# A row's load and the first value weights' split reordered, and ScalarE's part of a unit's split put behind the exponent

**Trace summary.** One profiled execution on the slowest core, in us unless ns is written; L12 is line 12 of the kernel. 1 busy time (PEld: TensorE's weight loads), 2 busy tenths in 40 slices (PEclk: granted clock), 3 DMA queues, 4 the chain that ended last, 5 costly groups with the idle time before them and its releaser, 6 DMA issues.

```text
span 1444.8 us, 20122 instructions
## 1 busy us (share of the span) xinstructions
PE 1409.8 (98%) x7714; PEld 1183.1 (82%) x7714; DVE 904.2 (63%) x1422; ACT 501.3 (35%) x730; POOL 77.1 (5%) x148
## 2 busy tenths in 40 slices
PE   4999999999999999999999999999999999999997
PEld 2787888888888888888888888888888888888897
DVE  6644655556777787876565676664555666674456
ACT  5223422234555443444222342122351323332233
POOL 0001111001100000000000101000000000010000
PEclk9999999999999999999999999999999999999998
DMA  9995567556711333324666666333333233366354
GB/s 385 408 385 216 176 220 245 179 171 202 234 46 59 103 117 116 116 73 148 205 191 197 192 187 195 118 96 102 92 98 101 89 98 92 96 199 190 104 145 172
DMA packets 65099, 236.87 MB, mean 164 GB/s; under 512 B 7232, under 2 KB 8128, under 8 KB 63744
## 3 DMA queue, kind: packets, MB, share of 16 engines
q1 hardware_dynamic: 43344, 157.83, 33.1%
q0 software_dynamic: 19712, 72.03, 15.8%
q10 hardware_dynamic: 1968, 5.95, 1.2%
HBM read 231.59 MB, written 4.19 MB: 163 GB/s over the span
## 4 chain that ended last, share of the span: by engine, by line
PE 88%; DVE 5%; DMA 4%; issue 1%; ACT 1%; SPq 1%; POOL 0%; DVEq 0%; POOLq 0%; ACTq 0%
PE ps L1385 86%; DMA modchunk<-in_modb 2%; PE ps L1613 2%; DMA kvmem<-in_ctxT 1%; DVE w_lo L798 1%; DVE modchunk L805 1%; SPq L358 0%; DVE stat L1065 0%; DMA cond_row<-in_cond 0%; DVE pooled L1346 0%; DVE tmp L917 0%; DVE kvmem L981 0%; DVE pt_lo L1104 0%; DVE main L921 0%; ACT w_hi L437 0%
## 5 line engine op out<-in xcount | busy, mean ns | idle before, releaser
L1385 PE MATMUL ps<-h_hi,w_hi 128*128 128x512 f32 (+1 forms) x1664 | 643.2, 387 | 2.0 <-DVE h_lo L872 1.2
L1385 PE MATMUL ps<-h_hi,w_lo 128*128 128x512 f32 (+1 forms) x1664 | 634.7, 381 | 0.0
L1385 PE MATMUL ps<-h_lo,w_hi 128*128 128x512 f32 (+1 forms) x1664 | 634.2, 381 | 0.0
L798 DVE TENSOR_TENSOR w_lo<-raw,w_hi 128x1024 fp32r<-128x1024 f32 x216 | 264.3, 1224 | 360.8 <-ACT w_hi L437 360.1
L437 ACT CAST w_hi<-raw 128x1024 fp32r<-128x1024 f32 x216 | 226.6, 1049 | 647.7 <-PE ps L1385 647.6
L1385 PEld LDWEIGHTS ps<-h_hi,w_hi 128*128 128x128 f32 x1664 | 312.9, 188 | 64.8 <-issue 6.2
L1385 PEld LDWEIGHTS ps<-h_hi,w_lo 128*128 128x128 f32 x1664 | 312.8, 188 | 60.8
L1385 PEld LDWEIGHTS ps<-h_lo,w_hi 128*128 128x128 f32 x1664 | 313.2, 188 | 57.3 <-issue 0.2
L805 DVE CUSTOM_DVE_ANT_0 modchunk<-modchunk,cond_row 128x1024 f32<-128x1024 f32 x128 | 154.7, 1219 | 19.8 <-DMA modchunk<-in_modb 19.6
L392 POOL DMA_DIRECT2D modchunk<-in_modb x128 | 67.6, 528 | 1144.2 <-DVE modacc L805 1118.9
L641 ACT CAST pt_hi<-ps 128x512 fp32r<-128x512 f32 (+1 forms) x48 | 30.7, 639 | 124.1 <-PE ps L1613 124.1
(11 more groups left out here) (206 smaller groups left out, 1342.1 us busy)
## 6 DMA issues: line engine op xcount, KB each, us to landing
raw<-in_weights SPq DMA_DIRECT2D x216, 512.0 KB, 3.6
modchunk<-in_modb POOLq DMA_DIRECT2D x128, 512.0 KB, 4.6
raw<-in_mod SPq DMA_DIRECT2D x32, 512.0 KB, 8.8
modchunk<-in_mod SPq DMA_DIRECT2D x16, 512.0 KB, 7.4
cond_row<-in_mod SPq DMA_DIRECT2D x16, 512.0 KB, 9.1
main<-in_xT SPq DMA_DIRECT2D x4, 1024.0 KB, 8.9
main<-in_xT ACTq DMA_DIRECT2D x4, 1024.0 KB, 4.9
out<-pooled SPq DMA_DIRECT2D x14, 256.0 KB, 2.1
```

The costliest lines, as they stand in the source:

```text
L798: nc.vector.tensor_tensor(w_lo[:, j % 2], src, w_hi[:, j % 2].bitcast(F32), ALU.subtract).then_inc(lo_ready, 1)
L1385: return nc.tensor.matmul(out, lhsT, rhs, start=start, stop=stop, skip_group_check=True)
```

**Old kernel.**

- median of 3 runs: 1447.53 us (1446.35 to 1448.02)
- the profiled execution's own time: 1446.44 us
- its span in the profile: 1444.8 us, 20122 instructions
- TensorE matmul (PE): 1409.8 us busy, 98%
- VectorE (DVE): 904.2 us busy, 63%
- ScalarE (ACT): 501.3 us busy, 35%
- GpSimd (POOL): 77.1 us busy, 5%
- chain that ended last: PE 88%, DVE 5%, DMA 4%

**Reference program.**

```python
def adaln(cond, w_mod, b_mod):
    m = jax.nn.silu(cond) @ w_mod + b_mod
    return jnp.split(m, 3, axis=-1)

def attn_fourier_layer(x, ctx, c, c_ctx, cos, sin, norm_g, w_mod, b_mod, w_in, sink, w_f, w_out, need_ctx_out):
    shift, scale, gate = adaln(c, w_mod, b_mod)
    shift_c, scale_c, gate_c = adaln(c_ctx, w_mod, b_mod)
    h = rmsnorm(x, norm_g) * (1.0 + scale[:, None]) + shift[:, None]
    hc = rmsnorm(ctx, norm_g) * (1.0 + scale_c) + shift_c
    q, k, v, f, z = jnp.split(h @ w_in, SPLIT0, axis=-1)
    ...
    y = jnp.concatenate([windowed_attention(q, k, v, kc, vc, sink), fourier_mix(f, w_f)], axis=-1)
    x = x + gate[:, None] * ((y * jax.nn.silu(z)) @ w_out)
```

**Change tried.** GpSimd's queue loads `cond_row` as soon as the last batch is used, ahead of the loads that wait for the last key unit. The first value unit's `hi` and `lo` stand ahead of the row's tanh and products. In a head's step, ScalarE's `hi` of a unit moves from ahead of the next queries' piece to behind the exponent; VectorE's order in a step stays.

```diff
             pool.dma_start(edges[:], edges_in).then_inc(rope_landed, 16)
+            pool.wait_ge(mod_used, BATCHES)
+            pool.dma_start(cond_row[:], cond_in).then_inc(cond_row_landed, 16)
             pool.wait_ge(lo_ready, HALVES)
...
-            pool.wait_ge(mod_used, BATCHES)
-            pool.dma_start(cond_row[:], cond_in).then_inc(cond_row_landed, 16)
...
                 split_pair(p, 1)
+            hi(G_K, HALVES)
             for k in range(2):
...
-            hi(G_K, HALVES)
             for m in range(GROUP):
                 act.wait_ge(bank_done, m + 1)
...
-                    if k in UNIT_SLOTS:
-                        s = UNIT_SLOTS.index(k)
-                        hi(i + G_Z, s + 2)
                     if k in QUERY_SLOTS:
...
                     if k < STEPS and (k or first):
                         exponent(i, k)
+                    if k in UNIT_SLOTS:
+                        s = UNIT_SLOTS.index(k)
+                        hi(i + G_Z, s + 2)
...
                 split_pair(p, 1)
+            lo(G_K, HALVES)
             for k in range(2):
                 half = slice(k * (D // 2), (k + 1) * (D // 2))
                 dve.wait_ge(cond_row_tanh, k + 1)
...
-            lo(G_K, HALVES)
             finish_keys()
```

**After the run.** Change in run time: +2.8%.

The changed kernel takes 1486.66 us (median of 5 runs, 1485.96 to 1488.44) against 1446.35 us for the kernel before, timed beside it (5 runs, 1444.30 to 1448.02). The ratio is 1.0282, with a 95% interval of 1.0271 to 1.0294: slower by some 40 us.

What follows compares the result with a forecast made beforehand. The prediction took TensorE, busy 1409.8 of 1444.8 us, to set the end. From 1447.5 us it added 38 for the attention and took off 1.5 for the opening: 1484 us, range 1474 to 1491.

Steps and rivals of the forecast that it cites:

- No room in the steps with a split: Attention, six steps of each head: the late cast delays results TensorE wants, some 10 us a head, 41 over four.
- step 11: Middle head of attention: VectorE's subtraction ends near 528.4, probabilities at 529.8, so TensorE waits about 2.0 us.
- The other five steps: Steps 2, 4, 6, 7, 9 of a head: TensorE waits 1.7, 1.4, 1.9, 1.4 and 1.8 us.
- The discount for the first and last head: Attention over four heads: 41 us taken as 38, since the first and last head carry other work.
- The opening: Before attention: the 2.4 us wait for value weights goes, copies of context keys may take 1 back: minus 1.5 us.
- The sum: Whole kernel: 1447.5 + 38 - 1.5 = 1484 us, range 1474 to 1491; slower given 0.95.
- The way to the other side: VectorE's subtraction ends within TensorE's fill-in products at every step: 1445 us; chances faster 0.03, the same 0.02.

Runs made afterwards that it cites:

- the opening's half alone: Kernel before with only the row's earlier load and the first value unit's earlier hi and lo, the cast staying ahead of the exponent: 1441.94 us, ratio 0.9974.

**Why the prediction held, and where its terms were off.**

The main cause, shown: moving ScalarE's cast of a weight unit behind the exponent makes VectorE stand some 2 us ahead of its subtraction in six steps of each head (24 of its 26 waits for the cast, 52.4 us in all, against 5.1 us in 4 waits before), and the step's own work, which TensorE needs, stands behind that subtraction in VectorE's program. With the cast's move alone the kernel took 1489.75 us against 1446.11; with the whole change and VectorE's subtraction moved behind the probabilities too, it took 1442.81.

- **No room in the steps with a split.** The forecast read from the trace of the kernel before that TensorE takes the probabilities of step 11 at 527.76 us, just behind their end at 527.70, and that the late cast would push them by about 2.0 us. It is 1.92 in the same head. The other five steps were given 1.7, 1.4, 1.9, 1.4 and 1.8 us and took 1.71, 1.47, 2.03, 1.48 and 1.93. Each was read from the result that TensorE wants next in that step: the next queries' low part in step 2, the turned tile's low part for the values in 6 and 9, the probabilities in 4 and 7. The waits after name these same releasers.
- **The engine's order is the mechanism.** In step 11 of the second head after the change, VectorE stood 1.86 us in front of the subtraction, until 541.57 us, while the turned tile that comes behind it in its program had been ready since 539.93. The Trainium skill, page "TensorE: Matmul & The Clock Gate", section "Architectural detail: the array is 16× 32×32, not 1× 128×128", states that ScalarE and VectorE take their instructions strictly first in, first out. The trace agrees.
- **The discount for the first and last head was wrong.** The sum over four heads came to 41 us and was cut to 38, since these heads carry other work. That work gave next to nothing back: they lost 9.97 and 10.50 us, against 10.54 and 10.68 in the middle, 41.7 in all.
- **The lower clock had no term.** One step without any wait lost 1.59 us, because behind a wait of 2.09 us the clock was low; the trace shows 0.51 in 570 to 572 us. Behind the last wait of the last head, of 2.01 us, it was low again (0.56 in 713 to 716 us): from the last turning to the next product that waits, the kernel after takes 21.24 us and the kernel before 19.62, another 1.6.
- **The opening was mis-sized.** It was given -1.5 us: the wait of 2.42 us for the first value weights, less 1 us that the row's two products might take back by standing ahead of the copies of the context keys. But that order was not new: the products stood ahead of these copies in the kernel before too (at 128.90 and 131.25 us, the copies from 133.53), and with the row loaded earlier the copies start at 130.48. Nothing was taken back: after the change TensorE waits for nothing between 126 and 395 us. And the pause had cost more than itself. In the trace of the kernel before, the matmuls behind it run at a granted clock of 0.75, 0.50 and 0.89 in three stretches of 2 us, and the first value tiles take 7.20 us (133.67 to 140.87) where they take 5.47 after the change (131.48 to 136.95). That is 1.73 us on top of the 2.19 by which they start earlier. With the opening's half alone the kernel took 1441.94 us against 1446.11, so this term is -4.2.
- **The sum.** 1484 was forecast, and 1486.66 came: the attention took more than the 38 us it was given (43.6 with the cast's move alone) and the opening gave 4.2 and not 1.5. The two errors partly cancelled, so the closeness of the sum is in part luck; the six steps came out one by one. The way to the other side, in which VectorE's subtraction ends within TensorE's fill-in work at every step, occurred at none of the six steps.

That the lower clock makes up most of the 1.7 us by which the opening gained beyond its earlier start rests on the traces. With the cast's move alone the pause was nearly the same, 2.29 us, the clock stayed at 1.00, and the first value tiles took 5.58 us and not 7.20. With ten extra products put into the pause they took 5.58 too, and the median fell to 1444.43 us, but the interval of that ratio (0.9984 to 1.0003) includes no difference. What decides whether the clock falls behind such a pause stays open.

**What to carry to other kernels.**

Where an engine's program is in order, moving half of a hand-over can stall all that stands behind the other half: whoever moves the producer (here the cast) must look at what stands behind the consumer on the other engine, and move that too. A busy share says little about it; VectorE was at 63% and its queue had no room in six steps of a head. To price such a move, write down for each step when the critical engine takes the result and when the result is ready; read over the start times of two neighbouring engines, the sum came within 2% here (41 against 41.7 us).

**What was not expected of the hardware.**

A pause of TensorE of 2.0 to 2.4 us can cost more than itself, as the granted clock falls behind some of these pauses. Stretches of the kernel after, behind two waits of 2.09 and 2.01 us (start and end in us, their length, then busy us and instructions of PE, PEld, DVE, ACT and POOL, the granted clock, the share of the DMA engines and GB/s):

```profile
570.00:572.00 2.00, 2.00 (x10) 1.81 (x9) 1.19 (x3) 0.83 (x2) 0.00 (x0) 0.51 0.48 193
572.00:574.00 2.00, 2.00 (x7) 1.56 (x7) 1.87 (x4) 0.55 (x2) 0.00 (x0) 0.64 0.00 0
574.00:576.00 2.00, 2.00 (x12) 1.85 (x11) 0.47 (x2) 0.00 (x0) 0.53 (x1) 1.00 0.00 0
...
713.00:716.00 3.00, 2.80 (x9) 2.42 (x10) 2.04 (x4) 1.53 (x2) 0.00 (x0) 0.56 0.90 213
716.00:718.00 2.00, 2.00 (x8) 1.59 (x8) 0.00 (x0) 0.00 (x0) 0.00 (x0) 0.80 0.80 303
```

At 0.51, about the level of 1.2 GHz, the matmuls of 512 columns start 0.43 us apart, at 1.00 they start 0.23 apart. The other 24 of TensorE's 26 waits in the attention had no such stretch behind them, among them one of 2.01 us that ended at 544.04 and the longest, of 2.14 us, at 461.56. With the cast's move alone it was two of 26 as well, behind waits of 2.09 and 2.01 us. So the loss of a wait is read from the step's length rather than from the wait alone.
